# Reordering two short instruction sequences in the gated-linear-attention stage of a hybrid backbone layer

**Profile.** How to read it: one execution, slowest core, us unless ns; L and a number is a source line. 1 busy time by engine, 2 the same in 40 slices (tenths; PEclk the granted TensorE clock), 3 DMA queues, 4 the chain that set the end, 5 groups by cost and what they waited for, 6 DMA issues and landing times.

```text
span 2779.5 us, 36256 instructions
## 1 busy us (share of the span) xinstructions
PE 2635.6 (95%) x14550; PEld 1962.7 (71%) x14550; DVE 1564.5 (56%) x2405; ACT 1186.4 (43%) x1866; POOL 236.8 (9%) x257
## 2 busy tenths in 40 slices
PE   5999799999999999999999999997799999999993
PEld 3444488888788677776767788885477777777772
DVE  1555666666333345445454443555777777777774
ACT  2311345545323223232232423343466666666663
POOL 1111100000000001010000000000011110101012
PEclk9999999999999999999999999998899999999997
DMA  9320000000101001010100010333779798888876
GB/s 292 126 87 34 1 1 0 0 0 0 61 31 46 7 1 54 1 50 4 31 24 31 35 61 31 148 110 140 269 271 317 275 320 283 305 299 301 296 261 206
DMA packets 176950, 334.26 MB, mean 120 GB/s; under 512 B 14392, under 2 KB 38456, under 8 KB 176798
## 3 DMA queue, kind: packets, MB, share of 16 engines
q1 hardware_dynamic: 165100, 303.74, 30.9%
q0 software_dynamic: 9472, 28.32, 3.9%
q10 hardware_dynamic: 2228, 0.11, 0.1%
HBM read 299.12 MB, written 33.03 MB: 120 GB/s over the span
## 4 chain that ended last, share of the span: by engine, by line
PE 66%; issue 22%; DMA 7%; DVE 2%; ACT 1%; POOL 1%; POOLq 0%; ACTq 0%; SPq 0%; DVEq 0%
PE ps L225 17%; PE ps L900 16%; DMA ffn_scratch<-WK 6%; PE ps L738 6%; PE ps L1188 5%; PE ps L698 5%; PE ps L1675 4%; PE ps L723 3%; PE ps L1272 1%; PE ps L1255 1%; PE ps L2218 1%; PE ps L345 1%; PE ps L1701 1%; PE ps L1248 1%; PE ps L1232 1%
## 5 line engine op out<-in xcount | busy, mean ns | idle before, releaser
L225 PE MATMUL ps<-RW,R 128*128 128x256 f32 (+1 forms) x1760 | 503.6, 440 | 0.0
L225 PEld LDWEIGHTS ps<-RW,R 128*128 128x128 f32 x1760 | 327.4, 190 | 141.6 <-issue 112.1
L2297 ACT ACTIVATE RWr<-R 128x1024 fp32r<-128x1024 f32 x384 | 378.0, 1054 | 72.1 <-PE ps L2218 69.4
L2392 DVE TENSOR_TENSOR W_low<-R,RWr 128x1024 fp32r<-128x1024 f32 x256 | 301.5, 1221 | 84.6 <-ACT RWr L2297 82.6
L2218 PE MATMUL ps<-RWr,R1r 128*128 128x512 f32 x1024 | 329.6, 396 | 6.0 <-DVE R1r L2380 4.2
L900 PE MATMUL ps<-W_high,tile_high 128*128 128x512 f32 x640 | 251.2, 392 | 7.3 <-DVE W_low L978 7.3
L900 PE MATMUL ps<-W_low,tile_high 128*128 128x512 f32 x640 | 250.7, 392 | 0.0
L900 PE MATMUL ps<-W_high,tile_low 128*128 128x512 f32 x640 | 250.5, 391 | 0.0
L2218 PEld LDWEIGHTS ps<-RWr,R1r 128*128 128x128 f32 x1024 | 193.0, 188 | 58.3 <-issue 14.2
L970 DVE TENSOR_TENSOR tile_low<-R,tile_high 128x1024 fp32r<-128x1024 f32 x80 | 97.9, 1224 | 163.8 <-ACT tile_high L926 163.6
L2392 DVE TENSOR_TENSOR tile_high<-R,RWr 128x1024 fp32r<-128x1024 f32 x128 | 150.9, 1221 | 29.8 <-ACT RWr L2297 29.4
(11 more groups left out here) (304 smaller groups left out, 4094.7 us busy)
## 6 DMA issues: line engine op xcount, KB each, us to landing
R<-in_w_dram SPq DMA_DIRECT2D x96, 2048.0 KB, 13.2
RW<-in_w_in_dram SPq DMA_DIRECT2D x7, 2048.0 KB, 7.9
R<-in_w_mod_dram SPq DMA_DIRECT2D x5, 2048.0 KB, 12.9
RW<-in_w_mod_dram SPq DMA_DIRECT2D x4, 2048.0 KB, 11.9
RW<-in_w_in_dram SPq DMA_DIRECT2D x8, 1024.0 KB, 7.1
WK<-in_w_mod_dram SPq DMA_DIRECT2D x3, 2048.0 KB, 9.0
xhat_scratch<-WK SPq DMA_DIRECT2D x10, 512.0 KB, 3.9
ffn_scratch<-WK SPq DMA_DIRECT2D x10, 512.0 KB, 5.1
```

What stands on the lines that cost most here:

```text
L225: m = pe.matmul(out, lhs(k), Wslot[slot][:, k, off:off + width], start=(k == 0), stop=(k == KD - 1))
L2297: act.activation(ring_high[n % RING], pair_raw[i][j][:, 2 * q:2 * q + 2, :], ACT.Copy).then_inc(S("weights_high"), 1)
L2392: dve.tensor_tensor(ring_low[n % RING], pair_raw[i][j][:, 2 * q:2 * q + 2, :], ring_high[n % RING].bitcast(F32), ALU.subtract).then_inc(S( ...
```

**Old kernel.**

- median of 3 runs: 2781.18 us (2780.9 to 2781.31)
- profiled execution: its time, its span: 2781.31 us, 2779.5 us
- busy in the span: PE, DVE, ACT, POOL: 95%, 56%, 43%, 9%
- chain that ended last: PE, issue, DMA: 66%, 22%, 7%
- GLA stage: about 955 to 1540 us of the span
- waits of PE in 950 to 1540 us that the trace names: 1.2 us for DVE (L1490), 0.5 us for ACT (L1322)
- window 1100 to 1139 us (opening of the second head): PE, DVE, ACT busy: 39.00, 28.59, 20.21 us of 39.00
- granted TensorE clock in that window: 1.00
- chain, a block of 16 PE passes at L225 (128x128 by 128x256): 3.46 us

**Task.**

```python
lg_f = heads(jax.nn.log_sigmoid(gk_f @ w_gk2_f + b_gk_f) / GLA_GATE_NORM, GLA_DK)   # lg_b likewise
def gla_chunked(q, k, v, logg, s0):
    b = jnp.cumsum(logg, axis=3)                 # within a chunk
    b_last = b[:, :, :, -1:, :]
    qe, ke, kd = q * jnp.exp(b), k * jnp.exp(-b), k * jnp.exp(b_last - b)
    A = jnp.where(tril, jnp.einsum('bhnid,bhnjd->bhnij', qe, ke), 0.0)
    o_intra = jnp.einsum('bhnij,bhnjv->bhniv', A, v)
    decay = jnp.exp(b_last[:, :, :, 0, :])
    kv_chunk = jnp.einsum('bhnjd,bhnjv->bhndv', kd, v)
    def step(S, xs):
        dec, kvc = xs
        return dec[..., None] * S + kvc, S
    s_final, s_before = lax.scan(step, s0, (decay, kv_chunk))
    o_inter = jnp.einsum('bhnid,bhndv->bhniv', qe, s_before)
    return (o_intra + o_inter).reshape(B, H, T, dv), s_final
```

**Patch.** Two orders change; no operation is added or removed. On TensorE the `FRESH` steps of `out` now issue, for each direction, the within-tile matmul (`amc`, all 128 output rows) and then the two state matmuls (`QE`, 64 output rows each), where before both within-tile matmuls came first and the four state matmuls after; the second within-tile matmul also carries `start=True` instead of `start=False`. On ScalarE the opening of a head runs `exps(h, 0)` ahead of `softplus(h, 1)`, and `exps(h, 1)` ahead of `softplus(h, 2)`.

```diff
@@ pe_gla, out(h, i)
                     t = pairs[i][d_]
                     o = 6 * BANK + slot_of(i, d_) * DV
                     if i in FRESH:
-                        pe.matmul(ps[:, o:o + DV], amc[FRESH.index(i) % 2][:, d_, :], vg[:, t, :], start=(d_ == 0), stop=False, skip_group_check=True)
-                for d_ in range(2):
-                    t = pairs[i][d_]
-                    o = 6 * BANK + slot_of(i, d_) * DV
+                        pe.matmul(ps[:, o:o + DV], amc[FRESH.index(i) % 2][:, d_, :], vg[:, t, :], start=True, stop=False, skip_group_check=True)
                     for x in range(2):
                         c_ = chunks_of[d_][x]
                         rows = slice(c_ * CHUNK, (c_ + 1) * CHUNK)
@@ act_gla, for h in range(GH)
                 if h:
                     for n in TAIL:
                         square(h - 1, n)
+                exps(h, 0)
                 softplus(h, 1)
-                exps(h, 0)
+                exps(h, 1)
                 softplus(h, 2)
-                exps(h, 1)
                 exps(h, 2)
                 keep_values(h, 0)
                 keep_values(h, 1)
```

**Effect.** Slower: a run takes 1.1% more time than it did.

| | before | after |
|---|---|---|
| median | 2781.24 us (2780.9 to 2781.82, 4 executions) | 2810.66 us (2801.66 to 2820.2, 4 executions) |
| ratio of the times, 95% interval | | 1.0106, 1.0066 to 1.0146 |
| profiled execution: time, span, mean granted clock | 2781.31 us, 2779.5 us, 0.979 | 2803.77 us, 2802.0 us, 0.978 |
| GLA stage, from its first gate to the first L900 pass | 954.96 to 1540.13: 585.17 us | 953.93 to 1563.64: 609.71 us |

The changed kernel is slower by 29.4 us in the median. Its executions lie apart: two at 2801.7 and 2804.5 us with a mean clock of 0.979 and 0.978, two at 2816.8 and 2820.2 us with 0.973. The profiled one, with 0.978, is of the quick kind. So the median of the four lies between the two groups, halfway from 2804.53 to 2816.79 us, and no execution took it. In the profiled one the GLA stage grew by 24.5 us (609.71 - 585.17), and nothing else grew.

The account below looks back on a forecast made before the run. TensorE was taken to set the pace in the GLA stage; 2781.2 + 18 us of waits (3.7 + 3 x 4.7) + 5 us of shape switches = 2804 us, between 2796 and 2810, with chance 0.95 for slower.

Parts of the forecast that it names:

- The third gate's hold: Opening of each head: TensorE's third gate waits for banks freed after the later softplus, 3.7 us first head, 3.4 us second.
- The leftover tile: A part later in the opening: TensorE's turn of the second leftover tile waits some 1.3 us more, in three heads.
- The shape switches: Two added switches of matmul shape on TensorE in 20 steps, about 0.23 us each; 0.25 us a step, 5 us in all.
- the second of the two added switches: In each of the 20 steps: taken as cheaper than the first, giving 0.25 us a step.
- The start flag: The changed start flag on TensorE's second within-tile matmul: costs nothing.
- running at full granted clock: Opening of a head: TensorE is busy throughout at full granted clock, so any wait goes into the end nearly in full.

Follow-up runs that it names:

- the long one: A traced execution of the changed kernel run once more, no edit: span 2816.4 us, clock 0.973; that run's median 2814.74 us, ratio 1.0101.

**Why the prediction was right in its waits and wrong in their price.**

The prediction was 2804 us, with 2810 us as its upper bound: TensorE would be held at the third gate of each head and at a leftover tile (18 us), and would lose 5 us by switching between matmul shapes. The measured median is 2810.66 us, against 2781.24 for the kernel before. It lies between quick executions (2801.7 to 2805.0 us) and long ones (2813.5 to 2820.2 us). The direction and the waits came out as forecast; the median did not. That the quick executions lie at 2804 us is in part luck. In the traced one the GLA stage grew by 24.5 us and not by 23: the steps cost 2.0 us more than forecast and a fall of the clock 1.7, the gates 0.6 and the leftover tile 1.6 less. The rest of that execution was 2.0 us shorter than before.

**The main cause.** ScalarE now takes the exponentials of a token part before the next part's softplus, but the exponentials need VectorE's sums, and so ScalarE idles 5.72 us ahead of the first exponentials of the second head. Softplus comes later, the first VectorE operation on it frees the PSUM banks later, and TensorE, which fills the whole opening with work, stands still 3.1 to 3.2 us ahead of the third gate in each of the four heads (12.6 us in the trace's waits). From gate to gate the loss is 3.41 us in the first head and 3.29 in the others: 13.3 us. With ScalarE's new order alone the kernel took 2802.56 us against 2783.34 for the kernel before on the same chip, 19.2 us more; with TensorE's new order alone 2787.79 us, 4.5 us more.

**The third gate's hold** was forecast at 3.7 us in the first head and 3.4 in the others and measured at 3.41 and 3.29. This step held, by following the semaphores through the timeline of before with the durations of its own rows.

**The leftover tile** was forecast to wait 1.3 us more in three heads. It waited 0.98 us, and came 1.1 us later by that, in two heads of the quick trace and in none of the long one. With the hole filled by matmuls, at full clock, it did so in all three heads. The mechanism was right and the size near; but behind a fall of the clock TensorE comes to the tile late anyway, and the wait is gone.

**The shape switches** were forecast at 0.25 us a step and measured at 0.35: twelve passes of a fresh step take 2.32 us where they took 1.97. Over 20 steps this is 7.0 us and not 5. The forecast took its price of 0.23 us from a row in which the four within-tile passes take 1.10 us. Only one of the five fresh steps of each head has such a row; in the others the same passes take 0.86 us, ahead of the same 64-row matmuls, so the row doesn't show the switch to them. That 0.25 us came out near the measured 0.35 is luck. The rows that show the switches lie behind: the 64-row passes take 1.01 us where four full ones take 0.86, and the sixteen passes after them 3.65 and not 3.46, together about 0.34 us. The forecast also made the second of the two added switches cheaper without a row for it. The start flag was forecast to cost nothing; it wasn't tried alone, but in the kernel before passes with it and without it start the same 0.22 us after one another. The Trainium skill, "TensorEngine Tiling (Array Packing)", section "Key Properties", says that "Changing tiling mode (not just tile) drains the TensorE"; the trace fits this, as the same passes with two more changes of shape take 0.35 us longer, but it doesn't show the drain itself.

**The step that failed: a wait was priced at its length alone.** The forecast read the openings of before as running at full granted clock, took that over to after, and left out what an idle TensorE does to its own clock. The trace of the kernel before had a case of it: at the end of the stage TensorE waits 3.52 us, and the granted clock is 0.83 in the 10 us behind. Behind the holes the granted clock falls from 2.4 to 1.2 GHz in some openings of some executions. In the traced quick execution it fell in one opening of four and cost 1.7 us; in the traced long one in all four, and cost about 3.1 us each (from the third gate to the turned tile 10.97 us where full clock gives 7.84), less what the leftover tile no longer waits. The quick execution's GLA stage grew by 24.5 us: 13.3 for the gates, 7.0 for the steps, 4.3 for one fall and the tile. The long one's grew by 32.4: about 13 for the gates, 7 for the steps, 12 for four falls.

That the fall comes from the hole, and not from the new orders, was shown twice. One added wait of 2.91 us per head in the kernel before, with neither order changed, cost 19.8 us in the median, though four delays of the gate are only 12.3 us (11.66 us from gate to gate where 8.59 was); the clock fell behind three of the four. In that trace the stage grew by 17.4 us, which is 12.3 and three falls of 1.7; the other 2.4 us of the median lie within the spread of the executions. Seven matmuls put into the same hole brought the loss to 13.9 us and all openings to full clock, and the stage of the trace was 4.8 us shorter. In the changed kernel the same matmuls brought the median from 2814.74 to 2804.74 us, and no execution had a mean clock under 0.978, where three of five had 0.973 without them. The times of single executions overlap in both pairs, so the traces and the clocks carry this more than the medians. The Trainium skill, "TensorE: Matmul & The Clock Gate", section "HAM oscillation — how this bites in real kernels", tells of a kernel whose waits drop TensorE to half rate each time; the traces here agree where the clock fell (0.74 of full in the 13 us around such a hole, against 1.00 without a fall). The Trainium skill, the same page, section "Part 1: The HAM clock gate (the "warmup" mystery)", also says that the gate watches activity on a free-running count, so that the same kernel has more or fewer matmuls at the low clock by how its start falls against that count. The same kernel with the same hole of 3.13 us did lose its clock in one execution and keep it in another, but no run here shows the count itself.

**What stays open.** Between the traced quick and long executions lie 14.4 us, of which the GLA stage explains 7.8. Behind it lie 3.5 us, at two places where the long execution ran at a lower clock: 1.3 us in the first passes behind the stage and 2.2 us some 225 us later (clock 0.77 over 15 us against 1.00). TensorE waits ahead of both in every trace, the kernel before's too (there 3.52 us ahead of the first, 1.66 and 1.17 us ahead of the second). So why the clock fell there in one execution and not, or for less time, in the other was not settled. The 3.1 us ahead of the stage arise almost all in the first 39 us, which the change doesn't touch. The kernel before spread over 8.7 us on the same chip with mean clocks of 0.978 to 0.980, and two of six executions with the hole filled took 2812 and 2813 us at clocks of 0.979 and 0.978. So another part of the spread is neither the change's nor, by these clocks, the clock's, and its cause stays open.

**What to carry to other kernels.**

Price a new wait of TensorE as its length plus a possible fall of its clock: here holes of about 3 us cost up to 3 us more each, and one more wait per head of 2.91 us made the kernel 19.8 us slower where its delays explain 12.3 and the falls seen in the trace 5.1. Before an engine's program is reordered, ask of each item what it waits for: work whose input comes from another engine belongs behind work that is ready and that others wait for. Where a hole can't be avoided, harmless matmuls in it can hold the clock; here seven of them per head gave back 5.9 and 10 us in the medians. They bought nothing over an execution whose clock had stayed up.

**What the runs showed of the hardware that was not expected.**

- The same hole of 3.13 us ahead of the same passes left the clock at 2.4 GHz in one execution (third gate 1.13 us) and took it to 1.2 in another (2.08 us). With a hole of 2.91 us the fall came later: the third gate took 1.16 us, and the sixteen passes behind it 8.73 and not 7.03.
- A pair of added shape changes, from 128x128 matmuls to 128x64 ones and back, cost 0.35 us together, with the work unchanged.
